# LayerNorm after layer 0's experts in one pass with its rows completed later, both state products on GpSimd, norm rows spread by DMA

**Profile.** One profiled execution on the slowest core, in us unless ns is written; L12 is line 12 of the kernel. 1 busy time (PEld: TensorE's weight loads), 2 busy tenths in 40 slices (PEclk: granted clock), 3 DMA queues, 4 the chain that ended last, 5 costly groups with the idle time before them and its releaser, 6 DMA issues.

```text
span 1762.0 us, 33433 instructions
## 1 busy us (share of the span) xinstructions
PE 1510.5 (86%) x14947; PEld 1023.8 (58%) x14947; DVE 931.6 (53%) x1920; ACT 166.5 (9%) x393; POOL 100.2 (6%) x109
## 2 busy tenths in 40 slices
PE   8998968788767999896666666799999999999998
PEld 6755535454434896453333333489699446789843
DVE  6754334543234884334322212398977563897746
ACT  3310010000100101000100000121100002400000
POOL 2000100000000530000000000040000001000000
PEclk9999988888889999898888888899999999999999
DMA  9479999999999959999999999945454335345420
GB/s 310 185 321 415 393 413 426 426 426 426 427 426 417 385 207 366 413 424 428 427 427 427 427 427 427 416 155 205 157 192 176 141 114 183 128 146 190 157 82 24
DMA packets 80849, 540.12 MB, mean 307 GB/s; under 512 B 7456, under 2 KB 9568, under 8 KB 54336
## 3 DMA queue, kind: packets, MB, share of 16 engines
q1 hardware_dynamic: 78864, 531.19, 74.8%
q0 software_dynamic: 1808, 6.69, 1.0%
q10 hardware_dynamic: 32, 0.07, 0.0%
HBM read 531.63 MB, written 6.29 MB: 305 GB/s over the span
## 4 chain that ended last, share of the span: by engine, by line
PE 56%; DMA 35%; DVE 5%; issue 1%; SPq 1%; ACT 1%; POOL 0%; DVEq 0%; POOLq 0%; ACTq 0%
DMA ring<-in_moe_w_up 32%; PE ps L967 14%; PE ps L1572 11%; PE ps L991 9%; PE ps L1390 3%; DMA ring<-in_moe_w_down 3%; PE ps L903 3%; PE ps L1542 2%; PE ps L931 2%; PE ps L1651 1%; PE ps L999 1%; PE ps L1011 1%; PE ps L1032 1%; PE ps L946 1%; PE ps L1042 1%
## 5 line engine op out<-in xcount | busy, mean ns | idle before, releaser
L991 PE MATMUL ps<-ring,work 128*32 128x256 f32 x3584 | 298.7, 506 | 206.8 <-DMA ring<-in_moe_w_up 206.5
L991 PEld LDWEIGHTS ps<-ring,work 128*32 128x32 f32 x3584 | 163.1, 144 | 336.9 <-issue 309.0
L2231 DVE TENSOR_TENSOR rowb<-rowb,ps 128x128 f32<-128x128 f32 x64 | 18.4, 288 | 355.0 <-ACT rowb L1888 355.0
L967 PE MATMUL ps<-ring,work 128*128 128x512 f32 x312 | 139.5, 592 | 0.0
L1011 PE MATMUL ps<-ring,multi 128*32 128x256 f32 x1920 | 115.1, 379 | 1.4 <-DMA ring<-in_moe_w_down 1.3
L967 PEld LDWEIGHTS ps<-ring,work 128*128 128x128 f32 x312 | 59.0, 190 | 72.7 <-issue 72.7
L1572 PE MATMUL ps<-hT,ring 128*128 128x128 f32 x768 | 95.7, 275 | 0.7 <-ACT hT L1801 0.7
L967 PE MATMUL ps<-work 128*128 128x512 f32 x212 | 96.0, 592 | 0.0
L1572 PEld LDWEIGHTS ps<-hT,ring 128*128 128x128 f32 x768 | 90.6, 192 | 1.1 <-issue 1.1
L1011 PEld LDWEIGHTS ps<-ring,multi 128*32 128x32 f32 x1920 | 61.8, 110 | 43.3 <-DMA ring<-in_moe_w_down 2.2
L1032 PE MATMUL ps<-hres,rowb 128*32 128x256 f32 (+1 forms) x1240 | 84.5, 387 | 1.6 <-DVE rowb L2198 1.6
(11 more groups left out here) (633 smaller groups left out, 2244.6 us busy)
## 6 DMA issues: line engine op xcount, KB each, us to landing
ring<-in_moe_w_up SPq DMA_DIRECT2D x62, 2048.0 KB, 23.1
ring<-in_moe_w_gate SPq DMA_DIRECT2D x60, 2048.0 KB, 18.8
ring<-in_moe_w_down SPq DMA_DIRECT2D x58, 2048.0 KB, 24.0
ring<-in_w_ff SPq DMA_DIRECT2D x32, 2048.0 KB, 8.8
ring<-in_sc_w_in SPq DMA_DIRECT2D x6, 2048.0 KB, 23.2
ring<-in_ssm_w_glu SPq DMA_DIRECT2D x4, 2048.0 KB, 18.8
ring<-in_lru_w_in SPq DMA_DIRECT2D x3, 2048.0 KB, 17.5
ring<-in_lru_w_out SPq DMA_DIRECT2D x2, 2048.0 KB, 21.5
```

Source lines behind the costliest of these rows:

```text
L967: mm = pe.matmul(ps[:, product_bank[n][i], :], left[:, k, :], right[:, k, :], start=(j == 0 and k == 0), stop=(j == pieces - 1 and k == 1))
L991: mm = pe.matmul(ps[32 * q:32 * q + 32, bank, 0:256].rearrange("p (u n) -> p u n", u=2), x[:, k, :], gu[:, k, :, P * q:P * q + P], start=( ...
```

**Old kernel.**

| | us |
|---|---|
| median of 3 runs | 1761.92 (1761.13 to 1763.7) |
| profiled execution | 1763.96, span 1762.0 |
| busy: PE / DVE / ACT / POOL | 1510.5 / 931.6 / 166.5 / 100.2 |
| mean granted TensorE clock | 0.92 |
| chain that ended last | PE 56%, DMA 35%, DVE 5% |

**Task.**

```python
def layer_norm(x, g, b):
    mu = jnp.mean(x, axis=-1, keepdims=True)
    var = jnp.mean(jnp.square(x - mu), axis=-1, keepdims=True)
    return (x - mu) * lax.rsqrt(var + LN_EPS) * g + b

def shortconv_mixer(h, w_in, conv_w, w_out):
    u = h @ w_in                                   # 1024 x 3072
    bg, cg, v = u[..., :D_CONV], u[..., D_CONV:2 * D_CONV], u[..., 2 * D_CONV:]
    return (bg * causal_depthwise_conv(cg * v, conv_w)) @ w_out

def first_block(x, meta_tokens, ...):
    h = jnp.concatenate([meta, x], axis=1)
    for i in range(DEPTH):
        mixed = rglru_mixer(h, ...) if i % 2 == 0 else shortconv_mixer(h, ...)
        h = layer_norm(ALPHA * h + mixed, ln_g[i, 0], ln_b[i, 0])        # mix0, mix1
        ffn = hierarchical_moe(h, ...)                                   # 32 experts, top 2
        h = layer_norm(ALPHA * h + ffn, ln_g[i, 1], ln_b[i, 1])          # ffn0, ffn1
    return h[:, N_META:]

def s5_mixer(x, ...):                              # first mixer of the second block
    _, _, h_re, h_im = lax.associative_scan(_complex_linear_combine, (a_re_t, a_im_t, bu_re, bu_im), axis=1)
    y = einsum('bsgp,gcp->bsgc', h_re, c_re) - einsum('bsgp,gcp->bsgc', h_im, c_im) + d_skip * u
    val, gate = jnp.split(gelu(y) @ w_glu, 2, axis=-1)
    return (val * sigmoid(gate)) @ w_out
```

**Patch.** Four things are changed.

- The norm after layer 0's experts (`ffn0`) writes (x - mean) / deviation straight from PSUM to `hres`. Gain and bias are applied per partition where the turned blocks are copied to `hT`: ScalarE takes three of the four halves and VectorE the last. The rows of `hres` are multiplied by gain and given the bias later, by four VectorE operations on 128x1024 after the convolution's last unit, ahead of the norm `mix1`.
- The rows of `ffn0` are fetched after the convolution's last product, and those of `mix1` only when the four operations are done, since both use the same columns. Most rows are now written to all 128 partitions by a DMA whose source is broadcast, in place of one row's DMA and two partition broadcasts.
- The first convolution units are put in another order; VectorE forms all weight sums of unit 1, and five filler matmuls are added around the meta tokens' sum.
- In the state stage GpSimd takes the cosine product too, for seven of eight groups, after it has completed both blocks of rows of `ffn1`; filler matmuls there go from six to three.

```diff
+            def spread_rows(n, behind=None, count=2):
+
+                pool.wait_ge(*nth(behind or f"{ln_order[ln_order.index(n) - 1]}_normed", count))
+                for dst, src in zip((gain_bc, bias_bc), ln_rows[n]):
+                    pool.dma_start(dst, src.to_broadcast([P, D])).then_inc(S("rows_loaded"), 16)
...
             pool.wait_ge(*nth("down0", EXTRA + 1))
-            broadcast_rows("ffn0")
...
                 if u == 0:
                     pool.wait_ge(*nth("meta_normed", 1))
-                elif u == 1:
-                    pool.wait_ge(*nth("ffn0_normed", u))
                 elif u == 2:
-                    pool.wait_ge(*nth("sc_tokens", 4))
+                    pool.wait_ge(*nth("sc_weights", 1))
                 else:
                     pool.wait_ge(*nth("sc_unit", u - 1))
                 if u == 0:
                     link(nc.gpsimd.tensor_tensor(t1, b12, b11, ALU.subtract))
                     link(nc.gpsimd.tensor_tensor(t2, b22, t1, ALU.subtract))
-                    nc.gpsimd.tensor_tensor(t4, b21, t2, ALU.subtract)
+                    nc.gpsimd.tensor_tensor(t4, b21, t2, ALU.subtract).then_inc(S("sc_diff"), 1)
                 else:
                     nc.gpsimd.tensor_tensor(t1, b12, b11, ALU.subtract).then_inc(S("sc_diff"), 1)
                 nc.gpsimd.tensor_tensor(b12, b22, b12, ALU.subtract).then_inc(S("sc_diff"), 1)
 
             sc_differences(0)
-            sc_differences(1)
             pool.wait_ge(*nth("maps_ready", 1))
             for t, (at_, n) in enumerate(((13124, 2048), (4884, SLOT), (8980, SLOT))):
                 pool.dma_start(tab_dram[t, :, 0:n], work[:, at_:at_ + n]).then_inc(S("tabs_stored"), 16)
             for u in range(2, SC_UNITS):
                 sc_differences(u)
...
             pool.wait_ge(*nth("sc_unit", SC_UNITS))
-            broadcast_rows("mix1")
+            spread_rows("ffn0", "mix0_normed", 3)
+            spread_rows("mix1", "ffn0_whole", 1)
             pool.wait_ge(*nth("down1", EXTRA + 1))
             broadcast_rows("ffn1")
...
-            pool.wait_ge(*nth("rows_ready", 2 * (ln_order.index("ffn1") + 1)))
-            pool.wait_ge(*nth("ffn1_turned", 2))
-            link(nc.gpsimd.tensor_tensor(hres[:, 1, :], hres[:, 1, :], gain_bc, ALU.mult))
-            nc.gpsimd.tensor_tensor(hres[:, 1, :], hres[:, 1, :], bias_bc, ALU.add).then_inc(S("ffn1_whole"), 1)
-
-            def second_rows(step_):
-
-                c = slice(512 * (step_ % 2), 512 * (step_ % 2) + 512)
-                if step_ == 0:
-                    pool.wait_ge(*nth("ffn1_turned", 4))
-                if step_ < 2:
-                    nc.gpsimd.tensor_tensor(hres[:, 2, c], hres[:, 2, c], gain_bc[:, c], ALU.mult).then_inc(S("second_scaled"), 1)
-                else:
-                    pool.wait_ge(*nth("second_scaled", step_ - 1))
-                    nc.gpsimd.tensor_tensor(hres[:, 2, c], hres[:, 2, c], bias_bc[:, c], ALU.add).then_inc(S("ffn1_whole"), 1)
+            pool.wait_ge(*nth("rows_ready", 4))
+            for i in range(2):
+                pool.wait_ge(*nth("ffn1_turned", 2 * i + 2))
+                link(nc.gpsimd.tensor_tensor(hres[:, i + 1, :], hres[:, i + 1, :], gain_bc, ALU.mult))
+                nc.gpsimd.tensor_tensor(hres[:, i + 1, :], hres[:, i + 1, :], bias_bc, ALU.add).then_inc(S("ffn1_whole"), 1)
+            pool.wait_ge(*nth("ffn1_whole", 2))
+            spread_rows("s5")
...
+                nc.gpsimd.tensor_tensor(s5_q1[b], s5_h[b], s5_cos[:, 4 * g:4 * g + 4, :].unsqueeze(1).to_broadcast([P, 2, 4, NCH]), ALU.mult)\
+                    .then_inc(S("s5_q"), 1)
                 nc.gpsimd.tensor_tensor(s5_q2[b], s5_h[b], s5_turns_[:, 0:3:2, 4 * g:4 * g + 4, :], ALU.mult).then_inc(S("s5_q2"), 1)
 
             for g in range(DC - 1):
-                if 2 <= g < 6:
-                    pool.wait_ge(*nth("s5_q", g))
-                    second_rows(g - 2)
                 s5_by_sine(g)
-            pool.wait_ge(*nth("ffn1_whole", 3))
-            broadcast_rows("s5")
-            broadcast_rows("mlp0")
-            broadcast_rows("mla")
+            spread_rows("mlp0")
+            spread_rows("mla")
...
             moe(0)
 
+            keep_busy(2)
             pe.wait_ge(*nth("meta_sum", 1))
             pe.matmul(ps[:, 4, 0:NTAIL], ones[:, :], meta_acc[:, 0, :], start=True, stop=True).then_inc(S("meta_summed"), 1)
+            keep_busy(3)
...
             transposes("ffn0", [1, 2], "ffn0_normed", bank=6, only=0, left="ffn0_left", between=meta_squares)
             pe.wait_ge(*nth("meta_normed", 1))
-            for u in range(3):
-                if u == 2:
-                    transposes("ffn0", [1, 2], "ffn0_normed", bank=6, only=1)
-                slot_wait(pe, f"sc_{('cg', 'v', 'bg')[u]}0")
-                if u == 1:
-                    pe.wait_ge(*nth("ffn0_taken", 2))
-                for i in (1, 2):
-                    if u == 0:
-                        pe.wait_ge(*nth("ffn0_hT", i))
-                    sc_product(u, i)
-            pe.wait_ge(*nth("ffn0_hT", 4))
-            for u in range(2):
-                sc_weights_wait(u)
-                sc_product(u, 4)
-            for step, i in enumerate((5, 7)):
+            slot_wait(pe, "sc_cg0")
+            for i in (1, 2):
+                pe.wait_ge(*nth("ffn0_hT", i))
+                sc_product(0, i)
+            transposes("ffn0", [1, 2], "ffn0_normed", bank=6, only=1, left="ffn0_left")
+            slot_wait(pe, "sc_v0")
+            for i in (1, 2):
+                sc_product(1, i)
+            pe.wait_ge(*nth("ffn0_hT", 3))
+            pe.wait_ge(*nth("ffn0_second", 1))
+            pe.wait_ge(*nth("sc_diff", 1))
+            sc_product(0, 4)
+            pe.wait_ge(*nth("sc_diff", 2))
+            for step, i in enumerate((5, 7, 6, 3)):
                 pe.wait_ge(*nth("sc_tokens", step + 1))
-                for u in range(2):
-                    sc_product(u, i)
-            pe.wait_ge(*nth("sc_tokens", 4))
-            for u in range(2):
-                sc_rest(u, (6, 3))
-            sc_weights_wait(2)
-            sc_rest(2, (6, 5, 7, 4, 3))
-            for u in range(3, SC_UNITS):
+                mm = sc_product(0, i)
+            mm.then_inc(S("sc_unit"), 1)
+            sc_weights_wait(1)
+            sc_rest(1, (6, 5, 7, 4, 3))
+            for u in range(2, SC_UNITS):
                 if u % 6 < 3:
                     slot_wait(pe, f"sc_{('cg', 'v', 'bg')[u % 3]}{u // 6}")
-                pe.wait_ge(*nth("sc_joined", u - 2))
+                if u > 2:
+                    pe.wait_ge(*nth("sc_joined", u - 2))
                 for i in (1, 2):
                     sc_product(u, i)
                 sc_weights_wait(u)
...
                 if l == 0:
-                    evac_turned("ffn0", blocks[-2:], bank=6, only=0, between=meta_sd)
+                    turned_first_layer(0, 0)
+                    turned_first_layer(0, 1)
                     deviations("ffn0", only=1)
-                    evac_turned("ffn0", blocks[-2:], bank=6, only=1)
+                    turned_first_layer(1, 0)
...
+            def turned_first_layer(i, h):
+
+                act.wait_ge(*nth("ffn0_turned", 2 * i + h + 1))
+                for m in range(4 * h, 4 * h + 4):
+                    if (i, m) == (0, 2):
+                        meta_sd()
+                    ins = A(hT_b[i][:, m], turned_tokens(m), ACT.Identity, scale=par[:, m, 12:13], bias=par[:, m, 13:14])
+                ins.then_inc(S("ffn0_hT"), 1)
...
+                def statistics_of(i):
+
+                    V.bn_stats(stats[:, i, 0:6], part_of(i, 0))
+                    link(V.bn_stats(stats[:, i, 6:12], part_of(i, 1)))
+                    V.bn_aggr(mean_var[:, i, 0:2], stats[:, i, :]).then_inc(S(f"ffn{l}_var"), 1)
+
+                def inverse_of(i):
+
+                    dve.wait_ge(*nth(f"ffn{l}_sd", i + 1))
+                    link(V.reciprocal(mean_var[:, i, 3:4], mean_var[:, i, 2:3]))
+
+                dve.wait_ge(*nth(f"combined{l}", NE))
+                statistics_of(0)
+                if l == 0:
+                    meta_rows()
+                    inverse_of(0)
+                    normed_half(0, 0, "ffn0_left")
+                    meta_deviations()
+                    normed_half(0, 1, "ffn0_normed")
+                    V.bn_stats(stats[:, 1, 0:6], part_of(1, 0))
+                    meta_normed()
+                    link(V.bn_stats(stats[:, 1, 6:12], part_of(1, 1)))
+                    V.bn_aggr(mean_var[:, 1, 0:2], stats[:, 1, :]).then_inc(S("ffn0_var"), 1)
+                    inverse_of(1)
+                    normed_half(1, 0, "ffn0_left")
+                    normed_half(1, 1, "ffn0_normed")
+                    dve.wait_ge(*nth("ffn0_turned", 4))
+                    for m in range(4, DC):
+                        ins = V.tensor_scalar(hT_b[1][:, m], turned_tokens(m), par[:, m, 12:13], par[:, m, 13:14], ALU.mult, ALU.add)
```

(144 more changed lines are left out.)

**Predicted.** It took TensorE to bound the convolution, two fetches the stretch after it, and VectorE, closely followed by TensorE, the state stage. -1 + 3 - 4.5 = -2.5 us gave 1759.5 us, range 1753 to 1770.

**Effect.** Run time went up by 0.80%.

The changed kernel takes 1776.12 us (1774.39 to 1778.48, 4 runs) against 1761.55 us before (1761.13 to 1763.70, 4 runs): a ratio of 1.0080, 95% interval 1.0068 to 1.0092, some 14.6 us slower. The profiled executions differ by 12.4 us (1776.32 and 1763.96 us; spans 1774.4 and 1762.0).

What follows compares the result with a forecast made beforehand.

Steps and rivals of the forecast that it cites:

- the length of the two fetches: Between convolution and layer 1's norm: two 1 MB fetches in line take 12 and 10 us, so 3 us late.
- budget of 19 us: From 658 us to about 682 us, less about 5 us of operations: some 19 us for both fetches without delay.
- the strongest way to slower: Fetches crawl behind queued expert loads, 18 us each; layer 1's routing starts about 14 us late, 1771 us; slower 0.31.
- The state stage: the term: Cosine products leaving VectorE and its earlier sums together save 4.5 us in the state stage and after it.
- 3 us from moving seven cosine products to GpSimd: State stage: VectorE sheds seven products, but TensorE follows closely, so 3 us gained, not seven operations' time.
- 1.5 us from VectorE's earlier sums: After the state stage: VectorE is earlier with sums for which TensorE waited 1.18 us; 1.5 us gained.
- its expected microsecond: Convolution after layer 0's experts: token sums start some 4 us earlier, but only early TensorE gaps count, about 1 us gained.

**Why the prediction was wrong.**

**The main cause.** The change puts two fetches of 1 MB in series between the convolution and layer 1's norm, with four VectorE operations between them, because both norms' rows use the same columns and the second may only be asked for when the first has been applied. Beside full queues of expert loads they took 16.3 and 15.3 us in the chain of waits. TensorE stood 13.5 us for the norm, the expert loads behind it shifted, and the kernel took 1776.12 in place of 1761.55 us. With the first fetch and the completion left out it took 1761.75 us, no different from before (0.9990 to 1.0009). With both fetches kept in series but cut to one row of 4 KB and a broadcast, it took 1763.29 us.

**The step that failed: the length of the two fetches.** The forecast gave the pair 12 and 10 us against a budget of 19 us, so 3 us late, and called 18 us each the strongest way to slower. (Two of 18 us overrun 19 us by 17 us, not by the 14 us that it gave; and its range ended at 1770 us, below the 1771 us of that rival.) That the norm would wait for two fetches in series was right, and so was the budget: 16.3 + 15.3 us overrun it by 12.6 us, within a microsecond of TensorE's wait of 13.5 us. The size was wrong. Its basis was a fetch of 4 KB that "showed up to 10 us". That 10 us was the time until GpSimd began the broadcast; the rows themselves had landed after 6.4 us, as the kernel before shows (KB, us from issue to landing, of the fetch at 659.60 us):

```profile
multi<-in_ln_b POOLq DMA_DIRECT2D x1, 4.0 KB, 6.4
```

Of the first large fetch, the second half landed 6.2 us behind the first (657.66 + 10.6 to 658.24 + 16.2): 524,288 bytes in that time are 85 GB/s, one fifth of the 425 GB/s that the DMA engines moved. The forecast never worked out what share of full DMA engines a fetch would get.

In the changed kernel's counts the spread rows add 1344 packets and 6.24 MB to GpSimd's queue, about 4 KB a packet once the small ones they replace are taken out (12 fetches of 128 packets are 1536, and 1536 x 4 KB are 6.3 MB). The expert loads' queue moved 94 packets and 1.29 MB from 657 to 660 us, 13.7 KB each. Packet by packet in turn, the rows would get 4/(4 + 13.7), so 23%, or some 97 GB/s; that is an estimate from those counts, near the 85 measured. Two stretches of the changed kernel in which the DMA engines were full bear it out. The lines give packets, MB and share of the engines; q0 is GpSimd's queue, q1 that of the weight loads. First 664 to 674 us, beside the expert loads, then 1277 to 1279 us, where another fetch of rows stood beside loads in packets of some 1.8 KB:

```profile
q1 hardware_dynamic: 231, 3.46, 82.0%
q0 software_dynamic: 226, 0.80, 19.6%
...
q0 software_dynamic: 139, 0.52, 66.7%
q1 hardware_dynamic: 154, 0.28, 39.4%
```

In both the two queues moved about as many packets, but the rows got 0.80 of 4.26 MB in the first and 0.52 of 0.80 MB in the second. The second large fetch did not go so evenly: 0.90 MB of its 1.05 MB had moved by 688.45 us, and the last 0.15 MB took until 695.38 us, beside 2.83 MB of loads; why stays open.

The Trainium skill, page "DMA: Bandwidth & Descriptors", section "Queues, rings and completion order", says that each DMA engine goes round its queues packet by packet; the trace agrees, with its 85 GB/s and the packet counts above. The Trainium skill, same page, section "Anatomy of one DMA", has a fit (2.0 us and the bytes at 436 GB/s) that would give an estimate of 3.2 us for 512 KB. No fetch of 512 KB here was as short as that: the first halves took 10.6 and 8.9 us beside the expert loads, 5.2 us at 1275.19 us beside loads in small packets, and 4.3 us at 1473.71 us, where little else moved, so the measurement decides.

**The state stage: the term was mis-sized.** The forecast took 3 us from moving seven cosine products to GpSimd and 1.5 us from VectorE's earlier sums. With that part alone the kernel gained 0.7 us (between 2.3 gained and 0.9 lost). Both mechanisms are in the trace of the whole change: in the steady groups TensorE's products follow every 3.27 us in place of 3.55 (1178.41, 1181.68, 1184.94 against 1156.91, 1160.46, 1164.01), and the gated product lost its 1.2 us wait and took 50.1 us in place of 51.6, so the 1.5 us came. The 3 us did not: the stretch from the norm to the gated product took 47.47 us before, 47.70 with the part alone and 49.17 in the whole change. What the groups gained went into time in which TensorE stood with nothing to wait for in the profile (3.8 us in the whole change, 0.6 before) and into its wait for the turned blocks from ScalarE (1.7 us, 0.7 before). The changed kernel's timeline shows the longest of these gaps among filler products, right after the experts:

```profile
1146.73 2.45 PE L1098 MATMUL ps<-w_route,before 128*128 128x288 f32 x9
...
1151.87 1.37 PE L1098 MATMUL ps<-w_route,before 128*128 128x288 f32 x5 [2.68 <-issue]
1153.07 1.91 PE L892 MATMUL ps<-ident,hres 128*128 128x128 f32 x16
```

VectorE had the first half ready at 1150.6 us, and its turning waited for those fillers until 1153.07.

**What held.** The convolution gained its expected microsecond: the products of its output begin 1.4 us earlier although layer 0's experts end 0.4 us later. As forecast, TensorE ran through the twelve units with hardly a gap, so the four microseconds by which the token sums moved forward (588.93 to 584.60 us) were worth little.

**How the parts add up**, in the profiled pair: -1.4 us to the end of the convolution, 13.6 us to the first turned block, 1.7 us in routing (the turned blocks and fillers behind the wait ran at a granted clock of 0.50 from 698.3 to 702 us), -1.8 us within the experts, 1.7 us in the state stage and -1.5 us in the gated product make the 12.4 us, but for rounding.

**What to carry to other kernels.**

Price a fetch by the share of the DMA engines that it gets beside what is queued there, not by its bytes alone or by a small fetch in the same place: a row sent 128 times over was cheap on the issuing engine (1.1 us of GpSimd for the pair, where two single rows took as much and their broadcasts 2.5 us more) and dear on full DMA engines (16.2 us to land, where one row took 6.2). Look at the packets of the loads that stand beside it, too: large ones left the rows 19% of the bytes, small ones 65%. Two norms that share one place for their rows make their fetches a series, and work put off to "later" lands in that series; look for the stretch where the put-off work runs before counting what the early stretch gains. And where a delay reaches a stage that streams weights, count it nearly whole, because the loads wait with it: here 14.0 us went into the experts and 12.2 us came out.

**What the runs showed of the hardware.**

- 512 KB of rows from GpSimd's queue (the second of a pair) took 16.2 us to land beside expert loads that filled the DMA engines in packets of some 15 KB, 6.5 us at 1275.78 us beside loads that filled them too, but in packets of some 1.8 KB, and 5.1 us at 1474.23 us, where little else moved. 4 KB took 6.2 us beside the expert loads and 2.4 us once they had run out.
- After TensorE had stood for 13.5 us, its granted clock was 0.50 of full speed (698.3 to 702 us), the lower of its two levels (1.2 GHz). Eight filler products then took 3.58 us; with the completion left out the same eight took 2.11 us.
- TensorE stood for 2.68 us among fillers without a releaser in the changed kernel (and 1.09 us more within the products), 2.87 us at the same place with the completion left out, 2.72 us there with the small fetches, and 1.76 us within the products with the state part alone; the kernel before lost 0.58 us. In the counts by stretch one packet of the instruction queue moves in or just ahead of each of those gaps, while the DMA engines are busy with data. Such a packet also moved between 1275.2 and 1282.3 us, beside rows and loads, and TensorE did not stand there. That TensorE waited for its instructions in the gaps is an inference; it was not tried.
